# Split float32 products for query, key, value and gates, and two value row tiles of the gated unit ahead of the last transposes

**Profiler page.** One profiled execution on the slowest core, in us unless ns is written; L12 is line 12 of the kernel. 1 busy time (PEld: TensorE's weight loads), 2 busy tenths in 40 slices (PEclk: granted clock), 3 DMA queues, 4 the chain that ended last, 5 costly groups with the idle time before them and its releaser, 6 DMA issues.

```text
span 2830.2 us, 34943 instructions
## 1 busy us (share of the span) xinstructions
PE 2766.5 (98%) x14554; PEld 2152.2 (76%) x14554; DVE 1307.0 (46%) x1986; ACT 702.7 (25%) x1192; POOL 311.3 (11%) x170
## 2 busy tenths in 40 slices
PE   8999998999999999999999999999999999999998
PEld 3445458884588888888879888868988888888887
DVE  3475897772533333333474553333364333333326
ACT  3234354320312211122132122232131111111122
POOL 0000354420000000000002212234300000000000
PEclk9999999999999999999999999999999999999999
DMA  4002022240121111111021222252322111112101
GB/s 157 30 31 90 30 103 97 77 145 23 30 76 45 51 52 45 44 53 51 30 94 53 87 66 74 79 188 74 133 60 60 45 44 44 44 54 64 44 16 75
DMA packets 162644, 188.18 MB, mean 66 GB/s; under 512 B 13536, under 2 KB 119392, under 8 KB 162144
## 3 DMA queue, kind: packets, MB, share of 16 engines
q1 hardware_dynamic: 162528, 186.54, 20.4%
HBM read 160.10 MB, written 25.23 MB: 65 GB/s over the span
## 4 chain that ended last, share of the span: by engine, by line
PE 88%; DVE 8%; issue 1%; POOL 1%; DMA 1%; ACT 1%; SPq 0%; DVEq 0%; ACTq 0%
PE ps L1291 68%; PE ps L961 6%; PE ps L1226 4%; DVE sb L2298 2%; DVE sb L2300 2%; PE ps L931 2%; PE ps L989 1%; PE ps L1137 1%; PE ps L1179 1%; DVE sb L2376 1%; PE ps L1175 1%; PE ps L1151 1%; PE ps L1111 1%; PE ps L953 1%; PE ps L1121 1%
## 5 line engine op out<-in xcount | busy, mean ns | idle before, releaser
L1291 PE MATMUL ps<-H_hi,v_hi 128*128 128x512 f32 x704 | 275.3, 391 | 3.1 <-DVE H_lo L2514 3.1
L1291 PE MATMUL ps<-H_lo,v_hi 128*128 128x512 f32 x704 | 275.0, 391 | 0.0
L1291 PE MATMUL ps<-H_hi,v_lo 128*128 128x512 f32 x704 | 274.8, 390 | 0.0
L1291 PE MATMUL ps<-F_hi,w_hi 128*128 128x512 f32 x512 | 199.4, 389 | 3.4 <-DVE F_lo L2514 3.4
L1291 PE MATMUL ps<-w_hi,ff_hi 128*128 128x512 f32 x512 | 199.6, 390 | 0.0
L1291 PE MATMUL ps<-w_hi,ff_lo 128*128 128x512 f32 x512 | 199.2, 389 | 0.0
L1291 PE MATMUL ps<-w_lo,ff_hi 128*128 128x512 f32 x512 | 199.2, 389 | 0.0
L1291 PE MATMUL ps<-F_hi,w_lo 128*128 128x512 f32 x512 | 199.2, 389 | 0.0
L1291 PE MATMUL ps<-F_lo,w_hi 128*128 128x512 f32 x512 | 199.2, 389 | 0.0
L2951 DVE TENSOR_TENSOR hg<-hg,ps 128x512 f32<-128x512 f32 x44 | 30.3, 688 | 350.6 <-PE ps L1291 350.6
L1291 PE MATMUL ps<-H_hi,tw_hi 128*128 128x512 f32 x448 | 175.6, 392 | 0.0
(11 more groups left out here) (340 smaller groups left out, 5342.3 us busy)
## 6 DMA issues: line engine op xcount, KB each, us to landing
wraw<-in_w_ff SPq DMA_DIRECT2D x32, 1024.0 KB, 5.4
traw<-in_w_in SPq DMA_DIRECT2D x28, 512.0 KB, 4.3
sb<-in_w_in SPq DMA_DIRECT2D x6, 2048.0 KB, 8.4
vraw<-in_w_gate SPq DMA_DIRECT2D x22, 512.0 KB, 5.1
vraw<-in_w_up SPq DMA_DIRECT2D x22, 512.0 KB, 6.4
vraw<-in_w_down SPq DMA_DIRECT2D x11, 1024.0 KB, 4.8
sb<-c_rows SPq DMA_DIRECT2D x16, 512.0 KB, 4.9
sb<-kv_rows SPq DMA_DIRECT2D x16, 512.0 KB, 7.2
```

Of the source, the lines that this page charges most:

```text
L1291: mm = nc.tensor.matmul(out_ap, stationary(a, k), moving(c, k), start=(k == 0 and n == 0), stop=(k == kts - 1 and n == 2))
```

**Starting point.**

| | before |
|---|---|
| time, median of 3 runs | 2827.46 us (2826.53 to 2830.43) |
| the profiled execution: its time, its span | 2832.01 us, 2830.2 us |
| TensorE busy | 2766.5 us (98%) |
| TensorE weight loads | 2152.2 us (76%) |
| VectorE busy | 1307.0 us (46%) |
| ScalarE busy | 702.7 us (25%) |
| GpSimd busy | 311.3 us (11%) |
| granted clock of TensorE, mean | 0.993 |

**Computes.**

```python
def first_block(x, norm_mix, w_in, conv_w, ...):
    h = rms_norm(x, norm_mix[l])
    proj = jnp.einsum("bsd,dc->bsc", h, w_in[l])
    q, k, v, z, b_f, b_b, a_f, a_b, su, sv = jnp.split(proj, SPLIT_POINTS, axis=-1)
    qkv = jax.nn.silu(short_conv(jnp.concatenate([q, k, v], axis=-1), conv_w[l]))
    o_a = bidir_gated_deltanet(qkv, z, b_f, b_b, a_f, a_b, ...)
    o_b = spatial_gating(su, sv, sgu_v_norm[l], sgu_w[l], sgu_b[l], sgu_out_norm[l])
    mix = jnp.concatenate([o_a, o_b], axis=-1)
    ...
```

**Patch.**

- The features are kept as `Hs[0]` (rounded, written by ScalarE) and `H_lo` (the rest, written by VectorE from the same bank, over X's rows). Each 128 columns of a weight slab are rounded by ScalarE (`round_columns`) and their rest is taken by GpSimd, over the raw slab. The 32 gate columns are split likewise.
- The twelve column tiles and the gate rows take three split products for each k-step in place of one plain float32 product.
- Behind column 11 GpSimd adds the two parts of the features to plain float32 again (`H_plain`), for SV, SU and Z, which stay plain.
- SV row tiles 0 and 1 both stand ahead of column 11's transposes (before: 0 ahead, 1 behind). The gate rows, columns 0 and 1 and the last normalized rows are interleaved in another order.
- The squares and sums of q are taken at columns 5 to 7 and those of k at 8 to 10 (before: both at 8 to 10). `block_args` with the mask goes from columns 6 and 7 to behind the normalization of q and k, and ScalarE's exponential of it behind the QT drains. The load of `sgu_w` goes from the start to behind that normalization.

```diff
@@ -75,21 +75,21 @@
-    order = [("norm", t, h) for t in range(6) for h in range(2)] + [("gate_rows", 0)]
+    order = [("norm", t, h) for t in range(5) for h in range(2)] + [("gate_rows", 0)]
+    order += [("norm", 5, h) for h in range(2)] + [("dense", 0, 0)]
     order += [("norm", t, h) for t in (6, 7) for h in range(2)]
-    order += [("dense", 0, 0), ("gate_rows", 1), ("dense", 0, 1), ("gates",)]
+    order += [("dense", 1, 0), ("gate_rows", 1), ("dense", 0, 1), ("gates",), ("dense", 1, 1)]
     for ct in range(13):
-        if 0 < ct < 12:
+        if 1 < ct < 12:
             order += [("dense", ct, h) for h in range(2)]
         if ct == 12:
-            order += [("SV", 0)]
+            order += [("SV", 0), ("SV", 1)]
         if ct > 0:
             order += [("cr",)]
-    order += [("SV", 1)]
     order += [(name, t) for name in ("KT", "QT") for t in range(NT)]
@@ -260,12 +260,12 @@
         cv = [area(TMP + 2056 + 1024 * b, SEQ) for b in range(2)]
-        sq = area(AT_X, 1024)
-        gate_f = area(AT_X + 2048, SEQ, parts=32)
+        gate_f = area(TMP + 3080, SEQ, parts=32)
         zst = area(SPARE - 1024, 512)
+        sq = area(SPARE - 512, 512)
         sgu_w = area(SPARE - 512, SG, P)
@@ -351,7 +351,13 @@
         fft = [plain_area(f"fft{b}", AT_WORK + 20480 + 512 * b, 512) for b in range(2)]
-        xn = area(AT_WORK + 8192, NT, D)
+        xn = area(AT_WORK, NT, D)
+        H_lo = split_area("Hq_lo", AT_X, NT, KT, P)
+        H_plain = plain_area("H_plain", AT_H, KT, SEQ)
+        wq_raw = [plain_area(f"wq{b}_raw", AT_W + 4096 * b, KT, 512) for b in range(2)]
+        wq_lo = [split_area(f"wq{b}_lo", AT_W + 4096 * b, KT, 512) for b in range(2)]
+        wq_hi = [split_area(f"wq_hi{b}", AT_WORK + 12288 + 1024 * b, KT, P) for b in range(4)]
+        wg = [split_area(f"wg_{n}", TMP + 2056 + 256 * q, KT, 32) for q, n in enumerate(("hi", "lo"))]
         xl = [area((AT_WORK + 8192, AT_WORK + 16384)[t // 4] + D * (t % 4), D) for t in range(NT)]
...
@@ -658,8 +666,7 @@
                 c0 = slab_cols[n]
-                sp.dma_start(ring[n % 2], w_in[:, c0:c0 + 512].rearrange("(k p) n -> p k n", p=P)
-                             ).then_inc(slab_in[n % 2], 16)
+                sp.dma_start(wq_raw[n % 2], w_in[:, c0:c0 + 512].rearrange("(k p) n -> p k n", p=P)).then_inc(slab_in[n % 2], 16)
@@ -672,7 +679,6 @@
             sp.dma_start(alog_row[:, 8:16], A["a_log_bwd"].partition_broadcast(P)).then_inc(consts_in, 16)
-            sp.dma_start(sgu_w, A["sgu_wT"].rearrange("g s t -> s g t")).then_inc(sguw_in, 16)
             for n in range(1, len(slab_cols)):
@@ -681,6 +687,7 @@
                     sp.wait_ge(qk_norm, NT)
+                    sp.dma_start(sgu_w, A["sgu_wT"].rearrange("g s t -> s g t")).then_inc(sguw_in, 16)
                     sp.dma_start(kv_rows[:, :, 0:GW].rearrange("t p c -> p t c"), QK[:, :, GW:2 * GW]).then_inc(k_out, 16)
...
@@ -930,6 +937,14 @@
+            def split_product(out_ap, stationary, moving, kts):
+
+                for k in range(kts):
+                    for n, (a, c) in enumerate(HI_LO):
+                        mm = nc.tensor.matmul(out_ap, stationary(a, k), moving(c, k), start=(k == 0 and n == 0),
+                                              stop=(k == kts - 1 and n == 2))
+                return mm
+
             def features_known(rows):
@@ -946,35 +961,38 @@
+            def features(h):
+
+                return lambda a, k: Hs[0][:, k, 512 * h:512 * h + 512] if a == 0 else H_lo[:, 4 * h:4 * h + 4, k, :]
+
             def gate_rows(h):
                 b = wait_bank(pe, *front("gate_rows", h))
-                for k in range(KT):
-                    mm = nc.tensor.matmul(ps[0:32, b, :], wgate[:, k, :], H[:, k, h * 512:h * 512 + 512],
-                                          start=(k == 0), stop=(k == KT - 1))
-                mm.then_inc(full[b], 1)
-
-            def feature_half(slot, ct, h):
+                split_product(ps[0:32, b, :], lambda a, k: wg[a][:, k, :], features(h), KT).then_inc(full[b], 1)
+
+            def feature_half(ct, h):
                 b = wait_bank(pe, *front("dense", ct, h))
-                for k in range(KT):
-                    mm = nc.tensor.matmul(ps[:, b, :], ring[slot][:, k, ct % 4 * P:(ct % 4 + 1) * P],
-                                          H[:, k, h * 512:h * 512 + 512], start=(k == 0), stop=(k == KT - 1))
-                mm.then_inc(full[b], 1)
+                c = ct % 4 * P
+                split_product(ps[:, b, :], lambda a, k: wq_hi[ct % 4][:, k, :] if a == 0 else wq_lo[ct // 4 % 2][:, k, c:c + P],
+                              features(h), KT).then_inc(full[b], 1)
             pe.wait_ge(ident_in, 16)
-            for t in range(6):
+            for t in range(5):
                 first_row(t)
             features_known(range(4))
-            pe.wait_ge(wgate_in, 16)
+            pe.wait_ge(proj_lo, 1)
             gate_rows(0)
+            first_row(5)
+            pe.wait_ge(proj_lo, 2)
+            feature_half(0, 0)
             first_row(6)
             first_row(7)
-            pe.wait_ge(slab_in[0], 16)
-            feature_half(0, 0, 0)
+            pe.wait_ge(proj_lo, 3)
+            feature_half(1, 0)
             features_known(range(4, NT))
             gate_rows(1)
-            feature_half(0, 0, 1)
+            feature_half(0, 1)
             for h in range(2):
@@ -982,24 +1000,26 @@
             mm.then_inc(full[b], 1)
+            feature_half(1, 1)
             def row_tile(slot, t, name):
+                if name == "SV":
+                    pe.wait_ge(H_back, t + 1)
                 b = wait_bank(pe, *front(name, t))
                 for k in range(KT):
-                    mm = nc.tensor.matmul(ps[:, b, :], H[:, k, t * P:(t + 1) * P], ring[slot][:, k, :],
+                    mm = nc.tensor.matmul(ps[:, b, :], H_plain[:, k, t * P:(t + 1) * P], wq_raw[slot][:, k, :],
                                           start=(k == 0), stop=(k == KT - 1))
             for ct in range(13):
-                if 0 < ct < 12:
-                    n = ct // 4
-                    if ct % 4 == 0:
-                        pe.wait_ge(slab_in[n % 2], 16 * (n // 2 + 1))
+                if 1 < ct < 12:
+                    pe.wait_ge(proj_lo, ct + 2)
                     for h in range(2):
-                        feature_half(n % 2, ct, h)
+                        feature_half(ct, h)
                 if ct == 12:
                     row_tile(1, 0, "SV")
+                    row_tile(1, 1, "SV")
                 if ct >= 1:
...
@@ -1558,8 +1569,20 @@
                     b = wait_full(act, *front("norm", t, h))
-                    nc.scalar.copy(H[:, 4 * h:4 * h + 4, t * P:(t + 1) * P], ps[:, b, :].rearrange("p (k c) -> p k c", c=P)
-                                   ).then_inc(drained[b], 1)
+                    nc.scalar.copy(Hs[0][:, 4 * h:4 * h + 4, t * P:(t + 1) * P], heads_of(ps[:, b, :], P)).then_inc(feat_hi, 1)
+
+            def round_columns(ct):
+
+                act.wait_ge(slab_in[ct // 4 % 2], 16 * (ct // 8 + 1))
+                c = ct % 4 * P
+                nc.scalar.copy(wq_hi[ct % 4].ap(), wq_raw[ct // 4 % 2][:, :, c:c + P]).then_inc(proj_hi, 1)
+
+            def raw_half(ct, h):
+                if ct < 12:
+                    if ct >= 2 and h == 0:
+                        act.wait_ge(conv_done, ct - 1)
+                    b = wait_full(act, *front("dense", ct, h))
+                    nc.scalar.copy(raw[ct % 2][:, 2 + 512 * h:514 + 512 * h], ps[:, b, :]).then_inc(drained[b], 1)
@@ -1570,27 +1593,29 @@
                 root(1, t)
+                if t == 3:
+                    act.wait_ge(wgate_in, 16)
+                    nc.scalar.copy(wg[0].ap(), wgate).then_inc(proj_hi, 1)
+                if t > 4:
+                    round_columns(t - 5)
             first_features(NT - 2)
             first_features(NT - 1)
+            round_columns(3)
             for h in range(2):
                 nc.scalar.copy(gate_f[:, 512 * h:512 * h + 512], ps[0:32, b, :]).then_inc(drained[b], 1)
+                if h == 0:
+                    act.wait_ge(pads_set, 1)
+                    raw_half(0, 0)
             act.wait_ge(consts_in, 16 * 10)
-            act.wait_ge(pads_set, 1)
-            def raw_half(ct, h):
-                if ct < 12:
-                    if ct >= 2 and h == 0:
-                        act.wait_ge(conv_done, ct - 1)
-                    b = wait_full(act, *front("dense", ct, h))
-                    nc.scalar.copy(raw[ct % 2][:, 2 + 512 * h:514 + 512 * h], ps[:, b, :]).then_inc(drained[b], 1)
-
             for ct in range(13):
-                raw_half(ct, 0)
+                if ct > 0:
+                    raw_half(ct, 0)
                 if ct >= 1:
@@ -1608,9 +1633,8 @@
                     nc.scalar.copy(CR, heads_of(ps[:, b, 0:2 * P], P)).then_inc(drained[b], 1)
-                if ct == 10:
-                    act.wait_ge(ex_set, 1)
```

(80 more changed lines are left out.)

**Forecast.** The prediction took TensorE to bound the part that changes. From 2827.5 us it took off 37.9 us of TensorE time and added 2.9 us of costs, giving 2792.5 us, in 2784 to 2803.

**Effect.** About level: a run takes 0.23% less time than it did.

| | before | after |
|---|---|---|
| time, median of 20 runs each | 2833.36 us | 2826.85 us |
| ratio after / before, 95% interval | | 0.9977 (0.9969 to 0.9985) |
| the profiled execution: its time, its span | 2832.01, 2830.2 us | 2826.97, 2825.2 us |
| TensorE busy | 2766.5 us | 2740.9 us |
| VectorE busy | 1307.0 us | 1358.1 us |

The kernel is faster, by 0.23% or 6.5 us. The forecast was 34.9 us, and the time lies outside the range. The forecast's sum began from 2827.5 us, the median of three runs; over twenty runs the kernel before takes 2833.4 us. That is 6 us of the distance between the two times and none of the distance between the two gains.

The account below looks back on a forecast made before the run.

Parts of the forecast that it names:

- A column of split products would take 10.8 us in place of 13.7, and the gate rows 3.1 us less: TensorE's columns and gate rows: 2.9 us saved a column, 34.8 us over twelve, plus 3.1 us for the gate rows.
- VectorE's column just fits under TensorE's: Convolved columns: VectorE takes some 10 us with gaps, against about 11.7 us of TensorE with its transposes.
- The kernel slower by way of a pace of 15 us a column: GpSimd and VectorE hinder each other, VectorE's column grows from 10 to over 15 us, about 2832 us; slower 0.03.
- GpSimd's rests take 3.1 us a column and are far below the column's time: Column tiles: GpSimd's rests take about 3.1 us a column, well under TensorE's 10.8 us.
- the order behind column 11: Two value tiles, 14 us, stand ahead of the last transposes instead of one; the order changes, not the sum.
- The block arguments and their exponential, now in front of the block drains: Ahead of the block drains: they may hold TensorE for 1 to 2 us.
- VectorE's rests of the features stretch the row prologue: Row prologue: over 1 us longer a row, filled by TensorE with gate rows and first columns; may cost 1 or 2 us.
- The inverse starts after transposes that TensorE paces: VectorE's triangular inverse, behind the columns: it follows transposes paced by TensorE, so the saving passes through it whole.
- the 37.9 us: TensorE time saved by split products: 34.8 us over twelve columns and 3.1 us in the gate rows.

**Why the change gave 6.5 us and not 35.**

The main cause is that GpSimd's work, which the forecast had beside TensorE, stopped VectorE, and VectorE stands between TensorE and its next work at both ends of the changed stretch. The gain was withheld in two places. Between column 10 and VectorE's inverse 12.3 us went, nearly all to the eight sums that turn the split features back into plain float32: without them the changed kernel's ratio to the kernel before fell from 0.9977 to 0.9935, which is 11.9 us, and the same number of sums in the kernel before, with nothing else changed, made it slower by 0.39%. At the front, up to the start of column 2, 16.3 us went, and there three things add up: the order of column 1 and the gates and GpSimd's rests of the weights, which are 10.9 us of it together, and a last part of 5.4 us that no run isolated.

- **A column of split products would take 10.8 us in place of 13.7, and the gate rows 3.1 us less: right, to some tenths.** The chain of waits shows 10.9 us for 48 products, and the second half of the gate rows took 5.6 us in place of 7.0. From the start of column 2 to that of column 10 the kernel before took 190.97 - 72.99 = 118.0 us and the changed one 96.2, which is 2.7 us a column.
- **VectorE's column just fits under TensorE's: right.** From column 2 to column 10 TensorE advanced by 12.0 us a column where some 11.7 was forecast, and did not wait. The kernel slower by way of a pace of 15 us a column did not come about.
- **GpSimd's rests take 3.1 us a column and are far below the column's time: right in size, wrong in what followed.** They took 2.5 us. But a VectorE step on two tiles that started while one ran waited for its end: steps on one element a partition took 2.35 us in place of 0.16, three times in the row prologue, and the mean of the 48 long convolution steps rose from 1285 to 1788 ns under the rests and the sums. With the weight rests left out it was 1448 ns and the first transposes came 4.6 us sooner; the time gained by it was not clear of noise (a ratio of 0.9972 against 0.9977).
- **The sum back to plain features had no price in the forecast: this step failed, by 11.9 us, the largest single cause that a run shows.** The forecast names the block arguments and the order behind column 11, with 1 to 2 us, but not the 23.2 us of GpSimd work that the diff puts exactly over column 11's convolution and squares. The four long steps of that convolution took 13.1 us in place of 5.2, the silu and with it the last transposes came 5.4 us after TensorE was free, and normalized queries and keys, the store of V and VectorE's inverse came behind that. Behind the wait TensorE's granted clock was 0.50 (220 to 225 us), so the transposes of queries and keys took 12.1 us with their waits, in place of 7.0. Without the sums the inverse started at 273.8 us in place of 285.5, 11.7 of the 12.3 us. The forecast did name blocking between the two engines as the way to a slower kernel, but only as a pace for all twelve columns at 15 us each. The columns had room: from 80 to 190 us the rests of the weights made a long step 1672 ns in place of 1285, some 1.5 us a column, and TensorE did not wait. What had no room was the last column, with no further column behind it.
- **The block arguments and their exponential, now in front of the block drains, may hold TensorE for 1 to 2 us: they cost nothing.** The exponential ended at 242.6 us, and the drains began only at 244.7, when the store of V had landed. TensorE waited 0.3 us for them. With value tile 1 put back behind the last transposes, the way from the sums to the inverse took 93.7 us in place of 91.5, so that part of the new order is a gain of some 2 us by these two traces.
- **VectorE's rests of the features stretch the row prologue, TensorE fills that with gate rows and first columns, and it costs 1 or 2 us: wrong by more than ten.** A row came every 3.4 us where nothing else held it, in place of 2.7, and not over 1 us later; but TensorE did not fill the stretch, and column 2 started at 80.4 us where 73.0 less 8.9 was expected, 64.1. With the first half of column 1 put back behind the gates, the first transposes came 5.8 us sooner: that 5.4 us product had stood behind the gates and covered the chain of gates, exponential and logarithm, first convolution and silu, which then lay open with a wait of 8.8 us. With the sums and the rests of the weights left out as well, column 2 started at 69.5 us. 5.4 us are left over. In that trace TensorE still waits 2.3 us for ScalarE ahead of the second half of the gate rows and 1.4 us ahead of the first transposes, and its first 24 gate products take 7.1 us, where 24 products take 5.5 later; VectorE's rests make a row come every 3.4 us in place of 2.7. The granted clock reads 1.00 there from 25 to 100 us. Which of these sets the 5.4 us was not isolated.
- **The clock was not in the sum.** The granted clock was 1.00 from 25 to 100 us before. After the change it was 0.89 from 40 to 55 us, 0.92 to 75 and 0.86 to 100. Behind its waits TensorE ran at the lower level, 1.2 GHz, with products 0.43 us apart in place of 0.23: column 2 took 11.67 us in place of 10.9. With no sums, no rests of the weights and the half of column 1 behind the gates, where the longest wait from 40 us on was 2.3 us, it read 1.00 in all of these windows.
- **The inverse starts after transposes that TensorE paces, so the saving passes through it whole: the reason was wrong.** The last transposes waited for VectorE and ScalarE, so the 37.9 us arrived at the start of the inverse as 7.7. What did arrive passed through, less some 3 us in the two profiles: from the start of the inverse to the end the kernel before took 2537.0 us and the changed one 2539.7.

The account, at the start of the inverse: 37.9 forecast, less 16.3 at the front, less 12.3 between column 10 and the inverse, less some 1.5 because a column gave 2.7 and not 2.9, is 7.8; the traces show 7.7. Without the sums, without the rests of the weights and with the half of column 1 behind the gates, the kernel took 0.9882 of the time before, 33 us less. It leaves out work that the result needs, so it shows where the saving went, not that all of it can be had.

The Trainium skill's page "SBUF — State Buffer", section "SBUF: two separate sides", says that VectorE and GpSimd share a pair of ports as an exclusive lock for a whole instruction, and that a VectorE operation needs the pair when it has two inputs in SBUF (against a GpSimd operation that reads SBUF) or runs in a two-port mode. The traces agree as far as they go: steps with two tiles were held (2.35 for 0.16 us), and a reduction beside the running sums was not (0.69 us). A scaling of one tile was held too (1.53 for 0.17 us); in which mode it ran, no row shows.

**What to carry to other kernels.**

Work handed to GpSimd is not free where VectorE's next step ends a chain: add up the GpSimd time that overlaps the chain, and put it under columns that have slack, not over the last one. When TensorE work is shortened or moved forward, look for the chain that it had covered, here the one from the gates to the first transposes. Order in front of a long chain can be worth as much as the work removed: a product of 5.4 us moved across the gates cost 4.8 to 5.8 us, about as much as two columns of split products saved.

**What the runs showed that was not expected.**

VectorE and GpSimd took turns when both had work: each long convolution step took 3.26 us under the sums, 2.0 more than its own 1.28, and in the kernel before with the added sums 2.8 us. Even a scaling over eight elements a partition took 1.5 us in place of 0.17.

Which engine starts first turned out either way later in the kernel. Timelines of VectorE and GpSimd around the end of the inverse, the changed kernel first, then the one with the first half of column 1 behind the gates:

```profile
406.61 8.50 DVE L2368 SCALAR_TENSOR_TENSOR sb<-sb 128x128 f32<-128x128 f32 x32
...
408.50 7.63 POOL L2090 COPY sb<-sb 128x512 f32<-128x512 f32 x2 [19.66 <-PE ps L1010]
```

```profile
403.33 10.78 DVE L2368 SCALAR_TENSOR_TENSOR sb<-sb 128x128 f32<-128x128 f32 x32
...
403.74 1.30 POOL L2090 COPY sb<-sb 128x512 f32<-128x512 f32 x2 [18.22 <-PE ps L1010]
```

In the first GpSimd is held (7.63 us for two copies), in the second VectorE is (10.78 in place of 8.50 us), and TensorE waits for it. The groups of the feed-forward products, by tile `F_hi`, show when they begin (first and last start):

```profile
L944 PE MATMUL ps<-F_hi,w_hi x512: 389/389/628, 750.4 to 1409.6; 128*128 128x512 f32 x171
```

```profile
L944 PE MATMUL ps<-F_hi,w_hi x512: 388/389/628, 750.5 to 1409.7; 128*128 128x512 f32 x171
```

The inverse had started 4.8 us sooner in the second kernel, yet these products start at the same time: from the inverse to there it is 464.9 us in the first and 469.8 in the second, 469.2 in the kernel with value tile 1 behind the transposes. The traces show where the lead of 4.8 us went. 1.4 us net went inside the inverse, where a small VectorE step of 0.18 us took 2.29 beside GpSimd's work. 2.3 us went in the steps shown here. The last 1.1 us went behind TensorE's waits, with a granted clock of 0.66 from 415 to 420 us in place of 1.00. Why the turns fell otherwise was not tested. That execution was the slowest of seven, 8 us above their median, so a difference of under 5 us behind the inverse says little when it comes from a single profile.
